# Hybrid decoder block: the 48 gate columns of the input projection with standing weights in two column halves, turned back by a folded identity

### What is the reference?

```python
h = rmsnorm(x, attn_norm[l])
proj = jnp.einsum('bsd,de->bse', h, w_in[l])
hq, hf, hi, hg, nq, kc, vc, ksl, vsl, kwn, vwn, gr = jnp.split(proj, split_at, axis=-1)
...
# in nsa_mixer, gate_raw = gr, 3 * 16 = 48 columns
gates = jax.nn.sigmoid(gate_raw.astype(jnp.float32)).reshape(B, S, H, 3)
...
o = gq[..., 0:1] * o_c + gq[..., 1:2] * o_s + gq[..., 2:3] * o_w
```

### What does the change do?

Before, a slice of `XT` (128 chunk rows by 128 tokens) is the stationary operand and 48 columns of weights move, 32 matmuls, with tokens on the partitions of the result. After, the 48 weight columns are stationary and all 256 tokens move, 16 matmuls. Even chunks accumulate into partitions 0 to 47, odd chunks into 64 to 111 of the same bank. ScalarE copies both halves into SBUF, into a tile that VectorE has set to zero; two further matmuls take 128 tokens each as stationary operand against a folded identity (two identities of 48 on top of each other), which adds the two halves and puts tokens on the partitions again. The saves with the norm factor then read 48 columns for each token tile, as before.

```diff
+        gatesT = scr[:, 0:SEQ]
+        gate_fold = scr[:, SEQ:SEQ + 48]
+        gates_zeroed = sem("gates_zeroed")
+        gatesT_saved = sem("gatesT_saved")
+        gates_turned = sem("gates_turned")
...
-                width, steps = (48, range(KC)) if ch == GATE_CH else (NCH, range(4 * i, 4 * i + 4))
                 if ch == GATE_CH:
                     pe.wait_ge(small_loaded, 16)
-                else:
-                    piece_ready(pe, first_piece(q) + i)
+                    for c in range(KC):
+                        rows = slice(64 * (c % 2), 64 * (c % 2) + 48)
+                        last = pe.matmul(bank[0][rows, 0:SEQ], WGATE[:, c, :], XT[:, c, :], start=c < 2, stop=c >= KC - 2)
+                    last.then_inc(gate_cols_done, 1)
+                    return
+                piece_ready(pe, first_piece(q) + i)
                 for tau in range(T):
-                    for c in steps:
-                        rhs = WGATE[:, c, :] if ch == GATE_CH else slot(first_piece(q) + i, NCH)[:, c % 4, :]
-                        last = pe.matmul(proj_bank(q, tau)[:, 0:width], XT[:, c, tau * P:(tau + 1) * P], rhs,
-                                         start=c == 0, stop=c == KC - 1)
-                last.then_inc(gate_cols_done if ch == GATE_CH else piece_used, 1)
+                    for c in range(4 * i, 4 * i + 4):
+                        last = pe.matmul(proj_bank(q, tau)[:, :], XT[:, c, tau * P:(tau + 1) * P],
+                                         slot(first_piece(q) + i, NCH)[:, c % 4, :], start=c == 0, stop=c == KC - 1)
+                last.then_inc(piece_used, 1)
+
+            def turn_gates():
+
+                pe.wait_ge(gatesT_saved, 2)
+                for tau in range(T):
+                    last = pe.matmul(bank[1][:, 48 * tau:48 * tau + 48], gatesT[0:112, tau * P:(tau + 1) * P],
+                                     gate_fold[0:112, :], start=True, stop=True)
+                last.then_inc(gates_turned, 1)
...
             for what, q, i in TAIL[2:]:
                 project(q, i)
+            turn_gates()
             pe.wait_ge(pcT_ready, 1)
...
             def save(q):
 
                 ch = ORDER[q]
+                width, src = NCH, (proj_bank(q, 0), proj_bank(q, 1))
                 if ch == GATE_CH:
                     act.wait_ge(gate_cols_done, 1)
+                    act.wait_ge(gates_zeroed, 1)
+                    for rows in (slice(0, 48), slice(64, 112)):
+                        act.activation(gatesT[rows, :], bank[0][rows, 0:SEQ], ACT.Copy).then_inc(gatesT_saved, 1)
+                    act.wait_ge(gates_turned, 1)
+                    width, src = 48, (bank[1][:, 0:48], bank[1][:, 48:96])
                 else:
                     act.wait_ge(piece_used, first_piece(q) + PP)
-                width = 48 if ch == GATE_CH else NCH
-                link(act, "act", act.activation(PJ[:, 0, ch * NCH:ch * NCH + width], proj_bank(q, 0)[:, 0:width], ACT.Copy,
+                link(act, "act", act.activation(PJ[:, 0, ch * NCH:ch * NCH + width], src[0][:, 0:width], ACT.Copy,
                                           scale=stat[:, 2:3]))
-                act.activation(PJ[:, 1, ch * NCH:ch * NCH + width], proj_bank(q, 1)[:, 0:width],
+                act.activation(PJ[:, 1, ch * NCH:ch * NCH + width], src[1][:, 0:width],
                                ACT.Copy, scale=stat[:, 3:4]).then_inc(proj_saved, 1)
...
             dve.wait_ge(hg_saved, 4)
             dve.tensor_scalar(rst, rst, 1.0 / 128, EPS, ALU.mult, ALU.add).then_inc(hg_ms, 1)
+            run(dve.memset(gatesT, 0.0))
+            dve.tensor_tensor(gate_fold, ident[:, 0:48], ident[:, 64:112], ALU.add).then_inc(gates_zeroed, 1)
```

### What did one profiled run look like?

How to read it: one execution, slowest core, us unless ns; L and a number is a source line. 1 busy time by engine, 2 the same in 40 slices (tenths; PEclk the granted TensorE clock), 3 DMA queues, 4 the chain that set the end, 5 groups by cost and what they waited for, 6 DMA issues and landing times.

```text
span 1660.7 us, 16555 instructions
## 1 busy us (share of the span) xinstructions
PE 1514.6 (91%) x6560; PEld 808.8 (49%) x6560; DVE 453.7 (27%) x681; ACT 293.8 (18%) x471; POOL 80.5 (5%) x90
## 2 busy tenths in 40 slices
PE   6999999999989979799989999889998989998985
PEld 5787555566558868443324433335433335332331
DVE  4752131242347645311102201111210121110112
ACT  5543020132144433110000100001000001000001
POOL 2000113112010020000000000000000000000000
PEclk8999999999879989799999999999999999999998
DMA  8555333343311336699999999999999999999993
GB/s 274 183 197 177 102 110 121 99 153 102 127 51 52 102 91 218 259 393 422 421 421 422 421 421 421 421 421 421 401 422 421 421 421 422 420 422 421 421 421 161
DMA packets 98219, 489.90 MB, mean 295 GB/s; under 512 B 8384, under 2 KB 12688, under 8 KB 47968
## 3 DMA queue, kind: packets, MB, share of 16 engines
q1 hardware_dynamic: 96912, 484.68, 73.6%
q0 software_dynamic: 944, 4.07, 0.9%
q10 hardware_dynamic: 288, 0.07, 0.0%
HBM read 486.70 MB, written 2.10 MB: 294 GB/s over the span
## 4 chain that ended last, share of the span: by engine, by line
PE 78%; DMA 13%; DVE 5%; ACT 2%; issue 1%; POOL 0%; SPq 0%; POOLq 0%; DVEq 0%; ACTq 0%
PE bank L1105 21%; PE bank L747 12%; DMA ring<-in_moe_w_up 11%; PE bank L1155 10%; PE bank L1138 7%; PE bank L711 4%; PE bank L1082 4%; PE bank L712 4%; PE bank L713 4%; PE bank L887 2%; PE bank L857 1%; PE bank L1004 1%; DMA ring<-in_moe_w_down 1%; PE bank L977 1%; PE bank L759 1%
## 5 line engine op out<-in xcount | busy, mean ns | idle before, releaser
L1105 PE MATMUL bank<-ring,xg 128*64 128x512 f32 x2048 | 459.8, 595 | 35.8 <-DMA ring<-in_moe_w_up 19.8
L1105 PEld LDWEIGHTS bank<-ring,xg 128*64 128x64 f32 x2048 | 150.1, 137 | 325.7 <-issue 260.4
L1155 PE MATMUL bank<-ring,scr 128*64 128x512 f32 x1024 | 229.8, 599 | 23.1 <-ACT scr L1439 13.9
L747 PE MATMUL bank<-ring,xt 128*128 128x512 f32 (+1 forms) x512 | 209.5, 567 | 2.1 <-ACT proj L1225 2.1
L1903 DVE TENSOR_TENSOR proj<-proj,bank 128x512 f32<-128x512 f32 x128 | 88.1, 688 | 267.3 <-PE bank L1138 266.6
L1155 PEld LDWEIGHTS bank<-ring,scr 128*64 128x64 f32 x1024 | 77.7, 137 | 158.5 <-issue 151.5
L747 PEld LDWEIGHTS bank<-ring,xt 128*128 128x128 f32 x512 | 94.6, 202 | 98.9 <-issue 95.8
L1138 PE MATMUL bank<-scr 128*128 128x512 f32 x256 | 114.1, 598 | 1.5 <-DVE scr L1894 1.5
L711 PE MATMUL bank<-w_hi,x_hi 128*128 128x512 f32 x192 | 76.5, 398 | 7.6 <-DVE w_lo L304 7.6
L1138 PEld LDWEIGHTS bank<-scr 128*128 128x128 f32 x256 | 47.3, 190 | 68.1 <-issue 68.1
L1894 DVE COPY scr<-bank 128x512 f32<-128x512 f32 x32 | 20.6, 685 | 216.9 <-PE bank L1155 216.9
(11 more groups left out here) (262 smaller groups left out, 1423.1 us busy)
## 6 DMA issues: line engine op xcount, KB each, us to landing
ring<-in_moe_w_gate SPq DMA_DIRECT2D x128, 1024.0 KB, 20.3
ring<-in_moe_w_up SPq DMA_DIRECT2D x128, 1024.0 KB, 21.5
ring<-in_moe_w_down SPq DMA_DIRECT2D x128, 1024.0 KB, 19.3
ring<-in_w_in SPq DMA_DIRECT2D x52, 1024.0 KB, 4.9
ring<-in_w_out SPq DMA_DIRECT2D x16, 1024.0 KB, 5.8
scr<-in_x SPq DMA_DIRECT2D x2, 1024.0 KB, 6.4
ring<-in_cmp_w_k SPq DMA_DIRECT2D x2, 1024.0 KB, 5.4
ring<-in_cmp_w_v SPq DMA_DIRECT2D x2, 1024.0 KB, 5.7
```

Source lines behind the costliest of these rows:

```text
L747: last = pe.matmul(proj_bank(q, tau)[:, 0:width], XT[:, c, tau * P:(tau + 1) * P], rhs, start=c == 0, stop=c == KC - 1)
L1105: last = pe.matmul(bank[w][64 * u:64 * u + 64, :], xg[:, c, (2 * i + u) * SLOTS:(2 * i + u + 1) * SLOTS], expert_slot(k)[:, cc * NCH:(cc + ...
L1155: last = pe.matmul(bank[2 + n][64 * u:64 * u + 64, :], hT[:, c, 64 * u:64 * u + 64], expert_slot(k)[:, n * NCH:(n + 1) * NCH], start=c == ...
```

### How fast was the old version?

| | before |
|---|---|
| median of 3 runs | 1656.68 us |
| lowest to highest | 1656.14 to 1656.72 us |
| the profiled execution: time, span | 1662.68 us, 1660.7 us |
| mean granted TensorE clock | 0.972 |
| PE busy | 1514.6 us (91%) |
| PEld busy | 808.8 us (49%) |
| DVE busy | 453.7 us (27%) |
| ACT busy | 293.8 us (18%) |
| chain of waits, by engine | PE 78%, DMA 13%, DVE 5%, ACT 2% |

### Faster or slower?

New time over old: 0.9942, so faster.

The kernel after takes 1648.98 us (median of 5 runs, 1648.39 to 1649.71) against 1656.72 us before (median of 5, 1656.14 to 1659.57). The ratio is 0.9942, 95% interval 0.9927 to 0.9957. On another occasion it was 1649.32 against 1657.24 us, ratio 0.9938 (0.9920 to 0.9955). The ratios are not those of the medians and put the gain higher, at 9.6 us (7.1 to 12.1) and 10.3 us (7.5 to 13.3); on that other occasion the runs of the kernel before spread from 1655.5 to 1665.0 us and those of the kernel after from 1645.1 to 1649.8 us.

The account below looks back on a forecast made before the run. TensorE, paced by weight loads, was taken as the limit where the change acts. Stage 3.5 + 1.0 + 0.6 = 5.1, say 5.4 us, saves about 5.7; 1656.7 - 5.5 = 1651.2 us, range 1649.8 to 1654.6.

Parts of the forecast that it names:

- the two halves overlap: Gate columns: 32 records of 256 moving columns, in two overlapping column halves, take about 3.5 us in place of 11.1.
- the price of the way back: Behind the gate product: two ScalarE copies with handovers 1.0 us, four turning records with drain 0.6 us.
- The work added on VectorE: Ahead of the compressed softmax: two added operations cost about 0.4 us, but its result had slack.
- Stage in all: Gate stage: 3.5 + 1.0 + 0.6 = 5.1, say 5.4 us; about 5.7 us saved.
- nothing for what stands just behind the stage: Stages behind are chained through attention and the output product; nearly all the stage's saving reaches the end, 5.5 us.
- something that comes at a given time: Gate stage: granted clock falls at about 467.4, then 0.50; the new product ends at about 467.9, clock hardly fallen.
- nothing forecast between the output projection and the experts: Expert weights follow slots freed by the chained stages; only the gate stage's saving passes on, 5.5 us at the end.
- The rival, a slower kernel,: Attention stage: idle gap and moved start make the clock fall, 10 us or more at 1.2 GHz, some 1661 us; slower 0.03.

### Why was the prediction right within the stage and wrong behind it?

**The main cause.** The 48-column form lost TensorE's clock. The kernel before was traced twice, and the page shown is the first. With 64 records of 48 moving columns, each behind a load of 128 stationary columns, the engine's records left no gap, yet the granted clock went from 1.00 to 0.50 about 3 us after the start of the gate columns, in both traces, and stayed there for 10 and over 13 us. The stage took 11.10 and 11.19 us. When only the number of moving columns was raised to 128, with the same loads, the clock held, the stage took 7.43 us and the kernel 1652.22 in place of 1657.24 us. By medians that is 5.0 of the 7.9 us which the change gave on that chip (1649.32 us), by the ratios 7.0 of 10.3 us. Of the rest, the traces show what the new form saves beyond the clock's fall in this stage: from the start of the gate columns to the output projection's first product it takes 29.4 us, the 128-column form 31.6.

The clock of all runs points the same way. The span times (1 - granted clock), an estimate of the time that a lowered clock costs, is in the mean of that chip's runs 45.5 us before (13 runs), 39.0 with 128 columns (8 runs) and 35.9 after (6 runs); the mean spans are 1656.5, 1649.8 and 1646.4 us. So nearly the whole difference goes with the clock, 6.5 of 6.7 us for the 128 columns and 9.6 of 10.1 for the change, and not all of it in the gate stage.

**Right: the two halves overlap.** The prediction took the experts' rate for records in column halves, 219 ns for 512 columns, and got 3.5 us for 32 records of 256. Measured: 3.68 us, and 7.12 us when all chunks were added up in partitions 0 to 47 of the result. The Trainium skill, page "TensorEngine Tiling (Array Packing)", section "When to Use Tiling", advises just this step, swapping the stationary and the streaming operand and tiling columns in two, when the streamed side has at most 64 columns; by that rule, the trace agrees.

**Right: the price of the way back.** Copies and turn were put at 1.6 us beside the old saves; from the last product to the save it is 1.54 us (462.30 to 463.84). The work added on VectorE cost nothing on the path, because TensorE does not wait for the compressed softmax: in the trace of the kernel after, its transposes follow the product ahead of them without a gap at 442.95 us. Stage in all, up to the sigmoid's table load: 5.7 us saved by forecast, 5.9 and 6.0 by the two traces of before against the one of after. That the forecast size fits is partly because the trace it was read from had the clock's fall in it.

**Wrong: nothing for what stands just behind the stage.** The prediction let the 5.7 us saved in the stage pass on as 5.5, on the ground that later stages are chained to it, and put a gain of their own at nothing. They are chained, but they got faster themselves. From the start of the gate columns to the output projection's first product the second trace of before takes 38.0 us and that of after 29.4, so 8.6 us were saved where the stage has 6.0. The other 2.6 us lie in two places. First, the half clock outlived the stage that caused it, and the eight records of the compressed branch behind the gate columns were busy for 6.5 us where they take 3.9 after: 1.2 us, from the sigmoid's table load to VectorE's last product of that branch (470.49 to 476.11 us against 464.49 to 468.87). Second, the clock was down once more at about 492 to 496 us, during the first attention products, which then ended later than ScalarE and VectorE: 1.4 us. In the first trace of before the clock had come back sooner, after 10 us, and neither place cost anything: there the whole difference is 5.9 us. The prediction had that trace alone, and treated the fall of the clock as something that comes at a given time, before which the new form has to be through, and not as a product of the old form. What lets the second fall come or stay away is open.

**Wrong: nothing forecast between the output projection and the experts.** From the output projection's first product, which stands among the attention units, to the experts' first the two traces of before take 189.7 and 190.0 us and the two of after 186.0, so 3.7 to 4.0 us more were saved. Windows of the second trace of before, then of after, in that stretch:

```profile
580.00:596.00 16.00, 14.61 (x75) 12.73 (x75) 4.77 (x12) 4.20 (x6) 0.00 (x0) 0.79 0.18 50
596.00:610.00 14.00, 6.14 (x21) 4.77 (x20) 12.03 (x10) 9.58 (x10) 10.39 (x8) 0.76 0.43 116
```

```profile
572.00:588.00 16.00, 11.16 (x71) 9.65 (x69) 8.53 (x15) 8.02 (x11) 2.63 (x2) 1.00 0.39 127
588.00:602.00 14.00, 9.59 (x30) 7.64 (x31) 8.94 (x6) 5.76 (x5) 7.76 (x7) 0.63 0.19 28
```

The clock falls twice there in the one, during the last attention units and again behind them, and once in the other. Each trace has a longer fall besides, just ahead of the experts. Summed over the whole stretch, the clock is down for 41.0 us in both traces of before (6.8, 6.8 and 27.3) and for 34.1 in both of after (10.2 and 23.9). Losing 6.8 us more at half speed would cost some 3.4 us, an estimate, and that is most of the difference. It follows neither the orientation of the gate columns nor a fall of the clock in their stage: the old form with half its chunks has 34.1 us of it (the stretch takes 186.3 us), and so has the new product without column halves (185.9); the new product carried out twice (189.6) and the 128-column form (189.8) have 41.0. What it does go with in all eight traces is the number of matmul records in the gate columns: 41.0 us in the four with 64 records, 34.1 in the four with 32. So the change, which halves them, may have brought this gain too, but eight single executions can line up by chance, and how 32 records could act more than 100 us later is seen nowhere. What decides it is open.

**The sum.** Between the second trace of before and the first of after, which start their gate columns at the same time: 8.6 us to the output projection, 4.0 up to the experts, less 1.6 given back from there to the end (972.0 against 973.6 us), make 11.0 us, the difference of the spans. The medians differ by 7.7 to 7.9, and how often each of the two losses behind the stage comes among the runs is not shown. The traces are single executions, and dips at 420 to 440 us, ahead of the change and in kernels of either form, move them by 2.7 to 5.7 us.

**The rival, a slower kernel,** asked for a new fall of the clock in the attention stage, brought about by the moved start and by TensorE's wait for the copies. It did not come as an addition: the clock does fall 17 us after the start of the gate columns, where TensorE waits for VectorE, but the traces of before have a fall there too (from about 488 us in the first and 482 us in the second).

The Trainium skill, page "TensorE: Matmul & The Clock Gate", section "What's actually happening", ties the 1.2 GHz state to an idle TensorE. The old gate stage differs from that by its records: they covered all of its 11.10 us, and the clock fell; the measurement decides. The ends of these records are modelled, so whether the array itself counted as idle under them is not shown.

### What carries over to other kernels?

Where a product has few moving columns behind full weight loads, look at the granted clock of the stage and of what comes behind it before pricing it by records: the busy share can be 100% while the clock is halved. Making the long side move, or even moving columns that nobody reads, can be cheaper than the lean form; here 128 columns took 7.43 us and 48 took 11.19. Take more than one trace of the kernel before when a term of the sum is a clock, and give the range room for the stretch behind it.

### What did the hardware show that was not expected?

- The granted clock fell under a TensorE whose records left no gap, in all three traces with 48 moving columns (2.5 to 3.1 us after the start of the gate columns; the third is the old form with half its chunks), and in none of the five with 128 or 256. A 1.5 us wait of TensorE stood ahead of the stage in old and new form alike, so that wait alone is not the cause.
- Once fallen, the clock stayed at 0.50 for 10 us in one execution and over 13 us in the other of the same kernel, and so the same code behind it, the compressed branch, cost 1.2 us more or nothing.
- Dips at 420 to 440 us came and went between executions of one kernel (0.51 and 1.00 at 425 to 430 us in the two traces of before) and shifted all that follows by up to 5.7 us.
